# A decoder layer's weight stream, moved in halves: 512 KB transfers, three under way

**Profile.** How to read it: one execution, slowest core, us unless ns; L and a number is a source line. 1 busy time by engine, 2 the same in 40 slices (tenths; PEclk the granted TensorE clock), 3 DMA queues, 4 the chain that set the end, 5 groups by cost and what they waited for, 6 DMA issues and landing times.

```text
span 352.5 us, 10109 instructions; the slowest of 8 cores (339.8 to 352.5 us)
## 1 busy us (share of the span) xinstructions
PE 308.8 (88%) x4572; PEld 268.8 (76%) x4572; DVE 164.2 (47%) x306; ACT 82.7 (23%) x130; POOL 23.8 (7%) x31
## 2 busy tenths in 40 slices
PE   0399999999999999799999899876598999897992
PEld 0288899998898988689999778776498876775940
DVE  2667799803743135237576442220133654443334
ACT  0882323132030020162246342200001211100011
POOL 0060437000000010000000010000000000000000
PEclk9999989999999899899999999996658888887786
DMA  7999518996784398946776699799999999996000
GB/s 124 336 322 337 190 68 168 277 298 189 204 256 141 121 292 301 313 172 207 273 240 241 210 304 354 225 319 320 329 349 338 340 340 341 339 337 259 2 2 31
DMA packets 13035, 86.45 MB, mean 245 GB/s; under 512 B 1678, under 2 KB 1806, under 8 KB 3392
## 3 DMA queue, kind: packets, MB, share of 16 engines
q1 hardware_dynamic: 12080, 83.56, 72.4%
q0 software_dynamic: 768, 2.13, 3.1%
q10 hardware_dynamic: 144, 0.11, 0.1%
HBM read 85.51 MB, written 0.28 MB: 243 GB/s over the span
## 4 chain that ended last, share of the span: by engine, by line
PE 86%; issue 5%; DVE 3%; DMA 3%; ACT 1%; POOL 0%; SPq 0%; DVEq 0%; ACTq 0%; POOLq 0%
PE ps L902 31%; PE ps L873 11%; PE ps L874 11%; PE ps L875 11%; PE ps L1020 6%; PE ps L1131 4%; DMA raw<-in_stream 3%; PE ps L992 2%; PE ps L1049 1%; PE ps L1105 1%; PE ps L1137 1%; PE ps L911 1%; PE ps L1072 1%; PE ps L1202 1%; PE ps L1092 1%
## 5 line engine op out<-in xcount | busy, mean ns | idle before, releaser
L902 PEld LDWEIGHTS ps<-h2T,raw 128*64 128x64 f32 x1408 | 55.3, 163 | 11.5 <-issue 11.3
L873 PE MATMUL ps<-xw_hi,w_hi 128*128 128x512 f32 (+1 forms) x128 | 48.3, 377 | 14.4 <-DVE w_lo L623 14.4
L902 PE MATMUL ps<-h2T,raw 128*64 128x66 f32 x1408 | 56.3, 250 | 5.1 <-issue 4.0
L874 PE MATMUL ps<-xw_lo,w_hi 128*128 128x512 f32 (+1 forms) x128 | 47.3, 370 | 0.0
L875 PE MATMUL ps<-xw_hi,w_lo 128*128 128x512 f32 (+1 forms) x128 | 47.2, 368 | 0.0
L609 DVE TENSOR_TENSOR w_lo<-raw,w_hi 128x2048 fp32r<-128x2048 f32 (+1 forms) x12 | 26.7, 2229 | 39.0 <-ACT w_hi L493 38.8
L902 PE MATMUL ps<-xq,raw 128*64 128x66 f32 x1152 | 38.8, 231 | 2.3 <-issue 2.3
L902 PEld LDWEIGHTS ps<-xq,raw 128*64 128x64 f32 x1152 | 37.3, 145 | 4.4 <-issue 4.1
L873 PEld LDWEIGHTS ps<-xw_hi,w_hi 128*128 128x128 f32 x128 | 25.0, 195 | 18.5 <-issue 14.6
L1020 PE MATMUL ps<-raw,a_raw 128*64 128x512 f32 x88 | 27.0, 709 | 2.1 <-issue 1.8
L873 PE MATMUL ps<-w_hi,xw_hi 128*128 128x256 f32 (+1 forms) x96 | 28.1, 293 | 0.0
(11 more groups left out here) (171 smaller groups left out, 363.9 us busy)
## 6 DMA issues: line engine op xcount, KB each, us to landing
raw<-in_stream SPq DMA_DIRECT2D x74, 1024.0 KB, 9.2
x_raw<-in_xT SPq DMA_DIRECT2D x4, 512.0 KB, 11.7
XR<-in_xr SPq DMA_DIRECT2D x1, 2048.0 KB, 14.7
raw<-in_stream SPq DMA_DIRECT2D x2, 512.0 KB, 11.4
table<-lines_scratch POOLq DMA_DIRECT2D x8, 128.0 KB, 6.5
table<-lines_scratch POOLq DMA_DIRECT2D x4, 194.0 KB, 4.8
con<-in_consts SPq DMA_DIRECT2D x1, 338.5 KB, 14.3
w_ffn<-in_ffn POOLq DMA_DIRECT2D x1, 264.0 KB, 9.3
```

The lines of the kernel that those rows point to most:

```text
L873: pe.matmul(dst, w[0], mv[0], start=first and i == 0, stop=False)
L874: pe.matmul(dst, w[0], mv[1], start=False, stop=False)
L902: ins = pe.matmul(dst[64 * side:64 * side + 64, f, :], raw[SLOT[n]][:, at:at + 64], moving(k), start=first and k == 0 and f == 0, stop=las ...
```

**Starting point.**

| What | Value |
|---|---|
| Median of 3 executions | 351.8 us (350.81 to 358.1) |
| The profiled execution: its own time, its span on the slowest core | 354.34 us, 352.5 us (core 2) |
| Spans of the eight cores | 339.8 to 352.5 us |
| Mean granted TensorE clock, cores 2 and 3; the other six | 0.903 and 0.919; 0.954 to 0.968 |
| Busy on core 2: TensorE matmuls, weight loads, VectorE, ScalarE | 88%, 76%, 47%, 23% |
| DMA: moved, mean rate | 86.45 MB, 245 GB/s |
| Stream queue; instruction queue of the whole span | 83.56 MB in 12080 packets; 36 packets, 0.59 MB |
| Core 2, 285 to 295 us: TensorE busy, granted clock, DMA share | 9.35 of 10 us, 0.81, 1.00 |
| Core 2, 335 to 345 us: the same | 9.70 of 10 us, 0.81, 0.01 |
| First matmul of an up projection, core 2 | 256.1 us |
| Last down unit's matmuls begin, core 2 | 341.00 us |

**Task.**

```python
h = rms_norm(x, pre_mix_norm)
attn_cols, hg_cols, gate_cols = split(h @ w_in)          # 1024 -> 4608 + 2048 + 2048
y_attn = attention_branch(attn_cols, rel_bias)           # 3 groups x 8 heads of 64, dilations 1, 4, 16
y_hgrn = hgrn2_branch(hg_cols, lb, hgrn_norm)            # 4 heads of 128
gates  = sigmoid(gate_cols).reshape(B, S, 2, 1024)
merged = gates[:, :, 0] * (y_attn @ w_branch_attn) + gates[:, :, 1] * (y_hgrn @ w_branch_hgrn)
x = x + rms_norm(merged @ w_out, post_mix_norm)
h = rms_norm(x, pre_ffn_norm)
u = h @ w_up                                             # 1024 -> 5632
c = conv_b + sum(conv_w[j] * shifted(u, j) for j in range(3))
gate, val = split(c)
x = x + rms_norm((gelu(gate) * val) @ w_down, post_ffn_norm)
```

**Modification.** Each unit is moved by two transfers of 512 KB (columns 0 to 1023 and 1024 to 2047 of the buffer), each with its own semaphore. A half is issued once the third half before it has landed, so three halves, 1.5 MB, are under way where three units were. The float32 units wait for the first half at their beginning, and for the second ahead of contraction step k = 2; down units and the split of the `PAST` units wait for both.

```diff
--- before.py
+++ after.py
@@ -119,7 +119,7 @@
 N_SLOTS = BASE_SLOTS + len(EXTRA_SLOTS)
 TOKENS_BEFORE = AT["OG", 1] + BASE_SLOTS
 HI_BUFS = 2
-IN_FLIGHT = 3
+HALVES_IN_FLIGHT = 3
 
 
 def whole_weights(n):
@@ -330,7 +330,8 @@
 
         landed = [sem(f"landed{i}") for i in range(N_SLOTS)]
         x_landed = [sem(f"x_landed{i}") for i in range(4)]
-        first_landed, first_hi = sem("first_landed"), sem("first_hi")
+        half_landed = [sem(f"half_landed{i}") for i in range(N_SLOTS)]
+        first_hi = sem("first_hi")
         par_landed, con_landed, rel_landed, norm_landed, tokens_landed = (
             sem("par_landed"), sem("con_landed"), sem("rel_landed"), sem("norm_landed"), sem("tokens_landed"))
         line_stored, table_landed, out_stored = sem("line_stored"), sem("table_landed"), sem("out_stored")
@@ -408,9 +409,13 @@
                     sp.wait_ge(mix_done, KC * RES)
                 if n == AFTER_VALUES:
                     sp.wait_ge(unit_done, done(AT["V2", 1]))
-                if n >= IN_FLIGHT + 1:
-                    sp.wait_ge(landed[SLOT[n - IN_FLIGHT]], 16 * SLOT_USE[n - IN_FLIGHT])
-                sp.dma_start(raw[s][:, :], A["stream"][n, :, :]).then_inc(landed[s], 16)
+                for half in range(2):
+                    earlier = 2 * n + half - HALVES_IN_FLIGHT
+                    if earlier >= 2:
+                        paced = (half_landed, landed)[earlier % 2][SLOT[earlier // 2]]
+                        sp.wait_ge(paced, 16 * SLOT_USE[earlier // 2])
+                    cols = slice(1024 * half, 1024 * half + 1024)
+                    sp.dma_start(raw[s][:, cols], A["stream"][n, :, cols]).then_inc((half_landed, landed)[half][s], 16)
 
 
             for i in range(4):
@@ -418,7 +423,7 @@
                 sp.dma_start(x_raw[:, ks, :], A["xT"][:, ks, :]).then_inc(x_landed[i], 16)
                 if i < 2:
                     cols = slice(1024 * i, 1024 * i + 1024)
-                    sp.dma_start(raw[0][:, cols], A["stream"][0, :, cols]).then_inc((first_landed, landed[0])[i], 16)
+                    sp.dma_start(raw[0][:, cols], A["stream"][0, :, cols]).then_inc((half_landed, landed)[i][0], 16)
             load(1)
             sp.dma_start(con[:, :], A["consts"]).then_inc(con_landed, 16)
             sp.dma_start(rel[:, :], A["rel_bias"]).then_inc(rel_landed, 16)
@@ -487,6 +492,7 @@
             run, tell = teller(act, act_step)
 
             def high_part(n):
+                act.wait_ge(half_landed[SLOT[n]], 16 * SLOT_USE[n])
                 act.wait_ge(landed[SLOT[n]], 16 * SLOT_USE[n])
                 if HI_BEFORE[n] is not None:
                     act.wait_ge(unit_done, done(HI_BEFORE[n]))
@@ -500,7 +506,7 @@
                     tell(act.activation(xw_hi[:, k, :], x_raw[:, k, :], ACT.Copy, scale=p("pre")[:, k:k + 1]), x_hi_done)
                 if i < 2:
                     cols = slice(1024 * i, 1024 * i + 1024)
-                    act.wait_ge((first_landed, landed[0])[i], 16)
+                    act.wait_ge((half_landed, landed)[i][0], 16)
                     tell(act.activation(w_hi[0][:, cols], raw[0][:, cols], ACT.Copy), (first_hi, hi_done)[i])
             for ks in (slice(0, 4), slice(4, 8)):
                 tell(act.activation(x_sq[:, ks, :], x_raw[:, ks, :], ACT.Square), sq_done)
@@ -880,9 +886,12 @@
 
             def weights_here(n):
                 if whole_weights(n):
-                    pe.wait_ge(landed[SLOT[n]], 16 * SLOT_USE[n])
+                    pe.wait_ge(half_landed[SLOT[n]], 16 * SLOT_USE[n])
                 else:
                     pe.wait_ge(lo_done, split_count(n))
+
+            def second_half_here(n):
+                pe.wait_ge(landed[SLOT[n]], 16 * SLOT_USE[n])
 
             def bank_free(q):
                 if q >= FILL_BANKS:
@@ -896,6 +905,8 @@
             def by_feature(dst, n, moving, first, last):
 
                 for k in range(4):
+                    if k == 2:
+                        second_half_here(n)
                     for f in range(4):
                         for side in range(2):
                             at = 512 * k + P * f + 64 * side
```

**After the run.** The kernel now needs 4.7% more time.

The kernel with the change takes 371.9 us (median of 4; 365.7 to 377.0) against 351.3 us: a ratio of 1.047, 95% interval 1.034 to 1.060. On a second chip the ratio was 1.060 (1.046 to 1.074). Executions of one kernel fall into a faster and a slower state, in which the cores of one die show a lower granted clock, so each ratio with an interval here compares the faster ones alone. By them the change costs 16.5 us on the first chip and 21 us on the second; the medians of all executions differ by 20.6 us.

What follows compares the result with a forecast made beforehand. The prediction took TensorE, not the weight stream, to set the pace from about 220 us on. From 351.8 us it took off 8 us of waits and added 1 us for 345 us, range 337 to 355.

Steps and rivals of the forecast that it cites:

- with 1.5 MB it should take half, about 4.7 us: Weight stream from about 220 us: a transfer's landing time, 9.3 us with 3 MB under way, halves with 1.5 MB.
- 300 GB/s and a stream that ends 9 us later: Weight stream, 34 MB: at 300 instead of 327 GB/s it ends 9 us later, absorbed by the 16 us lead.
- The rival: Weight stream: half transfers can't keep the queue fed, 270 GB/s, ends 22 us later, about 358 us; slower given 0.13.
- The lead: From about 220 us: stream ahead of TensorE by some 30 us at unit 42, still some 16 us at the end.
- The expected gain: TensorE from about 220 us: 8 of 12.1 us in ten waits go away as less is queued ahead of instruction loads.
- these waits are instruction loads: TensorE from about 220 us: ten waits no semaphore ends, 12.1 us, are instruction loads held up behind the stream.
- the early start saves nothing: TensorE from about 220 us: beginning on a unit's first half saves nothing by itself, since no landing ends a wait there.

**Why the prediction was wrong.**

- **The cause of the loss, shown.** The prediction was 345 us, 337 to 355; the kernel took 371.9 us. Three halves of 512 KB under way, 1.5 MB, are too few for the weight stream. From 215 to 320 us its rate fell from 322-329 to 247-270 GB/s per core, and with it a kernel in which TensorE set the pace became one in which the stream does (3% of the chain of waits before, 42% after). With the depth alone raised to four halves the kernel took 351.4 us, with six 352.5 us, against 351.3 us before the change. What happens inside at 1.5 MB is shown only in part: the DMA engines have no packet for more of the time (busy 89.2% where six halves gave 96.8%), and each packet is busy for longer.

- **The step that failed: "with 1.5 MB it should take half, about 4.7 us".** The prediction scaled a transfer's time from issue to landing with the bytes under way. By that measure the rate stays as it was. The prediction allowed for 300 GB/s and a stream that ends 9 us later, inside its lead over TensorE, so its sum charged the stream nothing. Measured medians over the cores were 9.3 to 9.5 us with 3 MB in whole units, 6.6 to 7.2 us with 2 MB (halves or whole units alike), and 5.8 to 6.5 us with 1.5 MB. Three halves in 5.8 to 6.5 us are 242 to 271 GB/s, which is the rate that was seen. Between 260 and 300 us the stream before the change moved 337 to 341 GB/s on every core. At 340 GB/s the 3.15, 2.10 and 1.57 MB pass in 9.3, 6.2 and 4.6 us, so by this estimate 0.4 to 1.0 us of each landing at 2 MB is not bytes in the queue, and 1.2 to 1.9 us at 1.5 MB. No run had more than 3 MB under way, so whether 340 GB/s is the ceiling isn't tested. The Trainium skill, "DMA: Bandwidth & Descriptors", section "Anatomy of one DMA — SWDGE (gpsimd) path", states for transfers issued by GpSimd a fixed cost of about 2 us each, most of it completion latency. The 1.2 to 1.9 us agree in size, for a stream that SyncE issues; what they are made of, no run here shows.

- **The rival was named, but mis-sized.** The prediction gave 270 GB/s, a stream that ends 22 us later and 358 us as the strongest way to the other side, with a chance of 0.13. The mechanism was right and came about at 247 to 270 GB/s. Over the eight cores the last issue moved by 32 us on average (from 310.8-317.3 to 339.8-351.0 us), on core 5 by 40 us, at 4.3 us a unit where it had been 3.1.

- **The lead was read on the wrong core.** The prediction let a lead of 16 us, between the last landing and the last down unit, absorb a slower stream. That was core 2, whose granted clock was 0.81 in that stage; it began its last down unit 23.7 us after the stream's last issue, the other seven cores 17.5 to 22.1 us after. On core 5, at a clock of 0.95, it was 18.4 us, some 10 us after the landing. With the change that distance is 5.2 us on core 5, as the unit begins with its last half. So 40 us of delay less 13 us of distance used up gives the 27 us by which this core ended later. Either lead was too short for a delay of this size. The eight cores ended some 18 us later on average.

- **The expected gain didn't come in step with the bytes under way.** The prediction took 12 us of TensorE's waits for instruction loads stuck behind the stream, and 8 us of them as won. From 215 to 320 us such waits in the units of 66-column matmuls came to 14.8 us per core before (mean of eight), and 5.3 us after the change; there, however, TensorE stands waiting for landings anyway, and the stretch holds less of its work. In the kernels that kept their speed they came to 10.3 us (six halves), 11.0 us (four halves) and 10.3 us (two whole units): fewer than before, but six halves are 3 MB again. On one core they ranged from 5.8 to 15.3 us with six halves and from 9.4 to 17.4 us before, each in a single profiled execution.

- **That these waits are instruction loads, the traces bear out.** On the eight cores before the change, from 226 to 322 us, there are 86 waits of matmuls that the profile puts down to nothing ("issue"). Every one ends 2.2 to 3.2 us after a packet of the instruction queue (median 2.5, the packets placed to 0.25 us), though these packets are mostly 6 to 9 us apart. On core 5, packets at 234.25, 264.25 and 290.50 us are followed by the ends of waits at 236.72, 266.69 and 292.97 us. With six halves under way 66 of 68 waits ended in the same span behind a packet, with two whole units 64 of 70, so this distance didn't shrink with the bytes under way. Why a packet comes too late at some places and not at others, and whether the stream delays it, no run tested. The Trainium skill, "Runtime: NRT & Kernel Launch", section "Instruction fetch mechanics", states that instructions come in blocks of 16 KiB, 256 instructions, by a DMA queue of their own. The traces agree in amount (36 packets, 0.59 MB in the whole span).

- **Right, within the noise: the early start saves nothing.** With halves still three under way but TensorE waiting for whole units, the kernel took 373.7 us beside 373.0 us on the same chip. The prediction argued this from a stream that is far ahead, which it no longer was, so that it came out is partly luck. In the changed kernel the stream is just ahead, and yet the early start shows no gain. A likely reason, argued and not tested, is that SyncE issues by landings and not by TensorE, and that the last unit, a down unit, needs both halves.

- **Open.** Two whole units under way made the kernel 1.0% faster than three (347.2 us, ratio 0.983 to 0.997), although TensorE then met some landings late, 13.2 us in ten waits on its slowest core. Fewer of the waits for instruction loads is a candidate, not shown.

**What to carry to other kernels.**

Size a prefetch in bytes under way, not in transfers. Here the time from issue to landing shrank less than the bytes did (9.3 us with 3 MB, about 7 with 2 MB, about 6 with 1.5 MB), and the rate fell with the difference: 2 MB held 294 to 311 GB/s whether as two transfers or four, and 1.5 MB gave 247 to 270. Before trimming the depth read two numbers: the landing time against bytes over rate, and how far the stream leads the consumer on the core with the highest clock. Read the chain after it too: with four halves the time was that of before, but the stream already made up 35% of the chain.

**What the runs showed of the hardware.**

- Transfers of 512 KB in 4 KB packets cost about 4% of the rate against 1 MB in 8 KB packets with 3 MB under way (303 to 316 against 322 to 329 GB/s), and nothing with 2 MB (294 to 311 both).
- The DMA busy share hides a stream that is short of work: 90.3% busy at 247 GB/s on one core, 96.0% at 327 GB/s on another, and 89.9% at 297 GB/s with two whole units.
- Three MB under way are more than this kernel needs: with 2 MB in whole units landing time fell from 9.3 to 7.0 us, the rate by some 7%, and the kernel's time didn't rise.
- TensorE's waits that nothing else in the profile ends, ended about 2.5 us after a packet of the instruction queue, in 86 of 86 cases before the change (core by core, 226 to 322 us).
